# Cross attention stages of an eight-core encoder layer: weight splits on one engine, row sums a block later, output projection in 416 columns

**Trace summary.** One profiled execution on the slowest core, in us unless ns is written; L12 is line 12 of the kernel. 1 busy time (PEld: TensorE's weight loads), 2 busy tenths in 40 slices (PEclk: granted clock), 3 DMA queues, 4 the chain that ended last, 5 costly groups with the idle time before them and its releaser, 6 DMA issues.

```text
span 625.6 us, 14402 instructions; the slowest of 8 cores (614.3 to 625.6 us)
## 1 busy us (share of the span) xinstructions
PE 563.5 (90%) x4478; PEld 546.1 (87%) x4478; DVE 435.3 (70%) x854; ACT 367.2 (59%) x779; POOL 236.8 (38%) x479
## 2 busy tenths in 40 slices
PE   2766899999999869889999899899999999999994
PEld 1766789999999759879999788899999999999993
DVE  4576357465666784988777494657599999996652
ACT  4697736454557555657666464436476666665540
POOL 3437568487684774751122002610022333330000
PEclk9979889999999987989999999999999999999997
DMA  8454101112021132422433273335467766767731
GB/s 229 161 153 118 52 27 52 32 46 52 27 76 28 26 106 98 139 89 79 155 104 102 67 213 106 130 107 174 122 199 201 200 199 202 199 187 209 228 112 54
DMA packets 25338, 76.01 MB, mean 122 GB/s; under 512 B 3632, under 2 KB 6704, under 8 KB 25136
## 3 DMA queue, kind: packets, MB, share of 16 engines
q1 hardware_dynamic: 25264, 75.09, 40.9%
HBM read 74.24 MB, written 0.84 MB: 120 GB/s over the span
## 4 chain that ended last, share of the span: by engine, by line
PE 54%; DVE 18%; issue 11%; POOL 5%; ACT 4%; DMA 3%; SPq 2%; DVEq 1%; POOLq 0%; ACTq 0%
DVE blk_lo L1520 6%; PE bank L852 6%; PE bank L796 6%; PE bank L797 6%; PE bank L798 6%; DVE conv L1716 4%; PE bank L769 3%; PE bank L771 3%; PE bank L770 3%; PE bank L853 3%; PE turned L912 2%; DMA x_raw<-in_x_turned 2%; PE ps_o L939 2%; DVE up L1724 2%; PE ps_s L769 1%
## 5 line engine op out<-in xcount | busy, mean ns | idle before, releaser
L1520 DVE TENSOR_TENSOR blk_lo<-blk_raw,blk_hi 128x1024 fp32r<-128x1024 f32 (+1 forms) x104 | 125.1, 1205 | 20.0 <-ACT blk_hi L1193 19.4
L1193 ACT CAST blk_hi<-blk_raw 128x1024 fp32r<-128x1024 f32 (+1 forms) x108 | 110.4, 1024 | 26.9 <-PE bank L853 15.9
L796 PE MATMUL bank<-wkv_hi,xk_hi 128*128 128x256 f32 x320 | 96.5, 302 | 11.6 <-DVE xk_lo L1415 10.8
L797 PE MATMUL bank<-wkv_lo,xk_hi 128*128 128x256 f32 x320 | 94.0, 294 | 0.0
L798 PE MATMUL bank<-wkv_hi,xk_lo 128*128 128x256 f32 x320 | 93.9, 293 | 0.0
L796 PEld LDWEIGHTS bank<-wkv_hi,xk_hi 128*128 128x128 f32 x320 | 65.0, 203 | 13.2 <-issue 11.8
L758 POOL TENSOR_TENSOR gated<-conv 128x206 f32<-128x206 f32 x22 | 34.0, 1546 | 84.3 <-DVE conv L1718 72.3
L797 PEld LDWEIGHTS bank<-wkv_lo,xk_hi 128*128 128x128 f32 x320 | 64.9, 203 | 0.8
L798 PEld LDWEIGHTS bank<-wkv_hi,xk_lo 128*128 128x128 f32 x320 | 64.9, 203 | 0.0
L771 PE MATMUL bank<-h_hi,blk_lo 128*128 128x208 f32 x224 | 62.5, 279 | 0.0
L769 PE MATMUL bank<-h_hi,blk_hi 128*128 128x208 f32 x224 | 62.3, 278 | 0.0
(11 more groups left out here) (264 smaller groups left out, 1886.6 us busy)
## 6 DMA issues: line engine op xcount, KB each, us to landing
blk_raw<-in_blocks SPq DMA_DIRECT2D x100, 512.0 KB, 4.2
w_raw<-in_w_in_units SPq DMA_DIRECT2D x22, 384.0 KB, 3.3
x_raw<-in_x_turned SPq DMA_DIRECT2D x8, 512.0 KB, 8.0
blk_raw<-in_blocks SPq DMA_DIRECT2D x8, 384.0 KB, 4.3
x_raw<-in_mem_turned SPq DMA_DIRECT2D x2, 512.0 KB, 6.0
mem_raw<-in_mem_turned SPq DMA_DIRECT2D x1, 1024.0 KB, 7.4
xq_raw<-in_window_turned SPq DMA_DIRECT2D x1, 832.0 KB, 11.2
x<-in_window_turned SPq DMA_DIRECT2D x1, 832.0 KB, 5.2
```

Of the source, the lines that this page charges most:

```text
L796: nc.tensor.matmul(out, x[0][:, k, :], w_hi[:, k, :], start=k == 0, stop=False)
L797: nc.tensor.matmul(out, x[0][:, k, :], w_lo[:, k, :], start=False, stop=False)
L1193: nc.scalar.copy(blk_hi[:, b % RING, 0:k, :], blk_raw[:, b % RAWS, 0:k, :]).then_inc(blk_hi_done, 1)
L1520: nc.vector.tensor_tensor(blk_lo[:, b % RING, 0:k, :], blk_raw[:, b % RAWS, 0:k, :], f32(blk_hi[:, b % RING, 0:k, :]), ALU.subtract).then_ ...
```

**Old kernel.**

| | before |
|---|---|
| median of 3 runs | 625.81 us (624.33 to 659.48) |
| profiled execution, time | 627.12 us |
| profiled execution, span of the slowest core | 625.6 us |
| spans of the 8 cores | 614.3 to 625.6 us |
| TensorE matmul busy | 563.5 us (90%) |
| VectorE busy | 435.3 us (70%) |
| ScalarE busy | 367.2 us (59%) |
| GpSimd busy | 236.8 us (38%) |

**Computes.**

```python
x = x + concat([d_out, g_out]) @ w_out
h = rmsnorm(x, norm_xattn_g);  m = rmsnorm(mem, norm_mem_g)
q = h @ w_xq                      # 4 heads of 256
mk, mv = m @ w_xkv                # 256 memory tokens
o = softmax(q @ mk.T * 256 ** -0.5) @ mv
x = x + o @ w_xo
u = rmsnorm(x, norm_ffn_g) @ w_up ...
```

**Modification.** All low parts of weight blocks are made by VectorE; `blocks_split` waits for one semaphore. VectorE's and GpSimd's order of work in the cross stages changes with it. The sums of the last two squares before xq stand behind xq's first block; in xo the row sums stand one block later, the last two of them behind w_up's first block. The two parts of the cross output lie side by side in `o_pair`, xo uses `paired`, and VectorE adds up both halves of its bank (`add_up`, two additions).

```diff
-POOL_BLOCKS = (XQ0 + 4, XQ0 + 6, XO0, XO0 + 2)
...
-        o_hi, o_lo = at("o_hi", [P, KT, WIN], F32R, 156), at("o_lo", [P, KT, WIN], F32R, 162.5)
+        o_pair = at("o_pair", [P, KT, 2, WIN], F32R, 156)
...
         def blocks_split(engine, b):
-            if b in POOL_BLOCKS:
-                engine.wait_ge(blk_split_pool, POOL_BLOCKS.index(b) + 1)
-            else:
-                engine.wait_ge(blk_split, b + 1 - sum(z < b for z in POOL_BLOCKS))
+            engine.wait_ge(blk_split, b + 1)
...
 # GpSimd
                 if n == 0:
-                    block_lo(XQ0 + 4)
-                    block_lo(XQ0 + 6)
-                    cross_scale(0)
-                    block_lo(XO0)
-                    cross_scale(1)
-                    block_lo(XO0 + 2)
-                    cross_scale(2)
-                    cross_scale(3)
+                    for h in range(X_HEADS):
+                        cross_scale(h)
...
 # TensorE
-            for m in range(sums, KT - 1):
-                row_sums(m, 0, WIN, sq2)
...
-                w = [z[:, b % RING, :, :] for z in (blk_hi, blk_lo)]
-                ins = three(late_banks[m % 4][:, 0:WIN], [((w[0][:, k, :], w[1][:, k, :]), (o_hi[:, k, :], o_lo[:, k, :])) for k in range(k0, k0 + count)],
-                            first=k0 == 0, last=k0 + count == KT)
+                ins = paired(b, late_banks[m % 4], o_pair, WIN, k0, count, k0, first=k0 == 0, last=k0 + count == KT)
...
             xq(0)
-            xq(1, range(KT // 2))
-            row_sums(KT - 1, 0, WIN, sq2)
-            xq(1, range(KT // 2, KT))
+            for m in range(sums, KT):
+                row_sums(m, 0, WIN, sq2)
+            xq(1)
...
-            row_sums(0, 1, WIN, sq2)
             for m in range(3, KT):
                 xo(m, 0, KT // 2)
-                row_sums(m - 2, 1, WIN, sq2)
+                row_sums(m - 3, 1, WIN, sq2)
                 xo(m, KT // 2, KT // 2)
-            row_sums(KT - 2, 1, WIN, sq2)
+            row_sums(KT - 3, 1, WIN, sq2)
...
                 if n == 0:
+                    row_sums(KT - 2, 1, WIN, sq2)
                     row_sums(KT - 1, 1, WIN, sq2)
...
 # VectorE
-            for m in range(4):
-                q_low(m)
+            q_low(0)
+            q_low(1)
+            block_lo(XQ0 + 4)
+            q_low(2)
+            q_low(3)
             block_lo(XQ0 + 5)
...
             q_low(5)
-            block_lo(XQ0 + 7)
+            block_lo(XQ0 + 6)
             cross_low(0)
             q_low(6)
             o_low(0)
+            block_lo(XQ0 + 7)
             cross_max(2)
             cross_low(1)
             cross_invert(2)
             q_low(7)
+            block_lo(XO0)
+            o_low(1)
             block_lo(XO0 + 1)
-            o_low(1)
             cross_low(2)
             cross_max(3)
             cross_invert(3)
             o_low(2)
-            block_lo(XO0 + 3)
+            block_lo(XO0 + 2)
             cross_low(3)
             o_low(3)
+            block_lo(XO0 + 3)
             for m in range(KT):
                 dve.wait_ge(xo_done, m + 1)
-                nc.vector.tensor_tensor(x2[:, m, :], late_banks[m % 4][:, 0:WIN], x1[:, m, :], ALU.add).then_inc(x2_done, 1)
+                add_up(x2[:, m, :], late_banks[m % 4], WIN, x1[:, m, :], x2_done)
```

More of the change, by code:

```diff
@@ L431, in build @@
         mixed_hi, mixed_split = sem("mixed_hi"), sem("mixed_split")
-        blk_hi_done, blk_split, blk_split_pool = sem("block_hi_done"), sem("block_split"), sem("block_split_by_pool")
+        blk_hi_done, blk_split = sem("block_hi_done"), sem("block_split")
         mem_hi_done, mem_split = sem("mem_hi_done"), sem("mem_split")
@@ L723, in _ @@
                                             ALU.mult, ALU.mult).then_inc(scaled, 1)
[L725 to L729, removed]
             def cross_scale(h):
@@ L1334, in o_high @@
                     act.wait_ge(x_mixed, 2 * h + e + 1)
-                    nc.scalar.copy(o_hi[:, 2 * h + e, :], (ps_m, ps_o)[e][:, 0:WIN]).then_inc(o_hi_done, 1)
+                    nc.scalar.copy(o_pair[:, 2 * h + e, 0, :], (ps_m, ps_o)[e][:, 0:WIN]).then_inc(o_hi_done, 1)
             block_hi(XQ0 + 4)
@@ L1664, in o_low @@
                     dve.wait_ge(o_hi_done, 2 * h + e + 1)
-                    nc.vector.tensor_tensor(o_lo[:, 2 * h + e, :], (ps_m, ps_o)[e][:, 0:WIN], f32(o_hi[:, 2 * h + e, :]), ALU.subtract).then_inc(o_split, 1)
-            for m in range(4):
-                q_low(m)
+                    nc.vector.tensor_tensor(o_pair[:, 2 * h + e, 1, :], (ps_m, ps_o)[e][:, 0:WIN], f32(o_pair[:, 2 * h + e, 0, :]), ALU.subtract).then_inc(o_split, 1)
+            q_low(0)
[3 more added lines that the diff above has]
+            q_low(3)
             block_lo(XQ0 + 5)
```

**Estimate beforehand.** TensorE was taken to bound the stages touched. The terms -1.5 - 1.5 - 1 + 1.5 - 2.3 + 0.3 were summed to about -4.5 us, giving 621.3 us, range 617.5 to 625.0.

**Effect.** Slower: a run takes 0.6% more time than it did.

The changed kernel takes 629.93 us (median, 628.72 to 630.06) beside 625.14 us for the kernel before on the same chip: ratio 1.006, 95% interval [1.0031, 1.009]. It is slower by about 4 us. The forecast was 621.3 us, 617.5 to 625.0.

What follows compares the result with a forecast made beforehand.

Steps and rivals of the forecast that it cites:

- the price of the moved splits: Cross softmax: VectorE's four added splits keep part of a 2.0 us wait and add new ones, together about 1.5 us given back.
- The strongest way to a loss: Cross softmax: VectorE's added splits delay every head's chain by a full split, eating the projection's gain; time about 627 us.
- Row sums: Squares before row sums, 1.7 us of TensorE waits: placing the sums later was to save 1 to 2 us.
- The diagonal: Before the row scales are spread: with GpSimd's split gone, the diagonal comes early enough that TensorE's 1.5 us wait goes.
- 1 us of gain that no step of it names: A -1 term in the forecast's sum, listed after the two of -1.5 us, without a stated place or reason.
- The pair: Output projection: two matmuls take 0.30 us a part against 0.33 us for three; 2 to 2.5 us saved over 64 parts.
- The give-back behind the last block: End of output projection: VectorE's second addition fits beside it except behind the last block, costing about 0.3 us.

**Why the prediction was wrong.**

The main cause of the loss: in the new order of VectorE the split of query block 6 stands behind a step that needs query block 5 finished. TensorE stands 2.5 us before block 6 and then, on seven of the eight cores, runs at half clock. With that split and the next one put earlier, and the same work on VectorE, the kernel took 623.3 us in place of 629.9 us; with block 6's split alone put earlier 624.7 us.

- The step that failed was the price of the moved splits: "part of the 2.0 us stays and new waits of 0.5 to 1 us", 1.5 us given back. On the slowest core TensorE stood 4.5 us for low parts of weight blocks. I counted how much VectorE has to do beside the softmax and took its splits as delays of the softmax chain. I did not follow, for each split that TensorE waits for, what stands ahead of it in VectorE's order. Alone, the move of the splits lengthened the stretch from w_out's end to the second spread of row scales from 73.6 to 76.9 us, a loss of 3.3 us, although it also took away the wait for the diagonal. The time went from 624.9 to 628.9 us, ratio 1.006 [1.0033, 1.0086]. The strongest way to a loss that I named, a delay of every head's softmax chain to about 627 us, was the wrong mechanism too: the first turned probabilities, for which TensorE had stood 2.0 us on the slowest core, cost 0.3 us in the changed kernel; what stood was the weight block.
- The split could not step ahead of the waiting step. Its input was there at 388.87 us and it began at 397.44 us, right behind the low part of q block 5. The Trainium skill says of ScalarE and VectorE that they are "strict FIFO" (TensorE: Matmul & The Clock Gate, Part 1, Architectural detail: the array is 16× 32×32, not 1× 128×128); the trace agrees by those 8.6 us.
- I priced a wait by its idle time alone. Behind the 2.5 us the granted clock fell from 1.00 to 0.50 on seven cores: on one of them 30 matmuls took 6.40 us where the usual spacing of 0.11 us makes 3.3 us, so the wait cost that core about 2.5 + 3.1 = 5.6 us. The Trainium skill has throttled as the default state, which activity releases (TensorE: Matmul & The Clock Gate, Part 1, What's actually happening); the trace agrees on these cores, with 0.50 behind the idle time and 1.00 further on in the matmuls, while the eighth core stayed at 1.00. Not all of this was new: the kernel before had half clock on every core within the first four blocks of the query projection, on one core for 17 matmuls in 3.40 us, and the typical core of the changed kernel has about twice that. An estimate from these rows: of the 3.0 us by which the stretch grew (73.6 to 76.6 us), about 1.6 us is clock, the rest idle time.
- Row sums, forecast to save 1 to 2 us: right in size, by luck in part. Alone they gave 1.4 us, 623.6 beside 625.0 us, ratio 0.998 [0.9963, 0.9997]. But most of the 1.7 us that TensorE stood for squares came back as two waits of about 0.7 us at the first query block. The larger gain was one that the forecast had booked for the splits: the wait for the diagonal fell from 1.5 us to 0.2 us or none, since the spread comes later behind the sums.
- The diagonal, forecast to come early enough once GpSimd no longer splits beside it: right. Its two operations took 0.45 us in place of 2.48 us, and TensorE no longer waits for it. The Trainium skill lists GpSimd's SBUF interfaces as shared with VectorE (GPSIMD Engine Reference, 1. Specifications); the trace agrees by these two durations. But either change takes this wait away without the other, so its 1.5 us and the row sums' 1.5 us should not have been added up: the waits for squares and for the diagonal were 3.2 us, and the two new waits at the first query block make 1.4 us.
- The sum also had 1 us of gain that no step of it names. It can only stand for the 2.0 us wait for the first turned probabilities. That wait did fall to 0.3 us, for a reason that the forecast did not see: beside GpSimd's split a low part of q had taken VectorE 2.44 us in place of 0.38 us. It was so on four cores only; on the other four TensorE had stood no more than 0.4 us.
- The pair, forecast at 2 to 2.5 us: right in spacing (0.30 us a part in place of 0.33 us, which makes 1.9 us over 64 parts), too large in effect. Alone it shortened the stretch by 2.2 us by the medians, and by 1.4 us where cores with as much half clock are compared, because TensorE then stood 1.3 us for squares during the output projection in place of 0.6 us. In the timed runs of the pair alone no gain can be seen, ratio 1.0013 [0.9983, 1.0042].
- The give-back behind the last block, forecast at 0.3 us because VectorE's second addition would fit beside the projection: too small. From xo's last matmul to the second spread the changed kernel takes 7.7 us where it took 6.2 us. TensorE stands 0.9 us for the last input part of w_up's first block: VectorE works without idle time there and starts the last block's additions 1.5 us after TensorE has started its last matmul of xo, 0.4 us with the pair alone. The row sums alone leave that end at about 6.6 us and the pair alone at 6.2 us; with both, and the splits back on GpSimd, it is 7.7 to 9.0 us. So the two gains do not add: together they left the time at 624.4 us, ratio 0.9994 [0.998, 1.0007].

**What to carry to other kernels.**

When work moves to another engine, look not only at how full that engine is but at its order: for each piece that a busier engine waits for, write down what stands ahead of it and what that waits for. Put the piece where its input is ready and the engine would stand idle anyway; here that was worth 6.6 us with no work removed. Price a wait of TensorE with the slow matmuls that may follow it: here they cost 1.6 to 3.1 us more behind a wait of 2.5 us on seven cores and nothing on the eighth. And compare cores with as much half clock: a median over all cores made the paired projection look 0.8 us better than it was.

**What the runs showed of the hardware.**

- A wait of 2.5 us in a stage where TensorE had been busy all the time brought the granted clock from 1.00 to 0.50 on seven of the eight cores of the changed kernel, for 3.3 us on one core and 6.4 us on another of the same execution. The eighth stood as long and stayed at 1.00. With the splits alone moved, the same wait had half clock behind it on four cores and not on the other four.
- Much shorter waits did it at times: with the splits back on GpSimd, a wait of 0.9 us before w_up's last input part was followed by a clock of 0.57 over 4 us on core 4, while core 0, with the same wait, stayed at 1.00. Which core pays is thus not told by the wait alone, and the cores' stretches differ by 1 to 5 us in one execution of the same program.
- The same split of 128x1024 took 1.22 us on VectorE and 2.39 us on GpSimd.
- Beside such a split on GpSimd, some operations of VectorE ended only shortly after it: a low part of q took 2.44 us in place of 0.38 us, the two of the diagonal 2.48 us in place of 0.45 us.
